# Eight unread products in the chunk scan, a later inverse, and four smaller moves, in a hybrid attention, RWKV-7 and ConvGLU block on eight cores

## The chip, the cores and the metric

The kernel runs on the 8 cores of one Trainium2 chip. The metric is the device time of the slowest core in microseconds (us): 444.93 us as the median of three runs (443.3, 444.93 and 446.5). Core n owns output tokens 128 n to 128 n + 127. There is no traffic between cores.

## The reference, cut to what matters

One layer on x of 1024 tokens by 1024 features, all in float32:

```python
xn = rms_norm(h, norm_mix_pre); p = xn @ w_in
y_att  = sink_window_attention(q, k, v, sinks)     # 8 heads of 64, chunks of 64, band of 2 chunks
y_rwkv = rwkv7_time_mix(p[..., 768:], ...)         # 8 heads of 64
#   S_t = S_{t-1} (diag(w_t) - kk_t^T (kk_t a_t)) + v_t^T k_t ;  y_t = S_t r_t
h = x + rms_norm(concat(y_att, y_rwkv) @ w_out, norm_mix_post)
u = conv3(rms_norm(h, norm_ffn_pre) @ w_up) + conv_b          # 2 x 2816 columns
y = h + rms_norm((gelu(gate) * val) @ w_down, norm_ffn_post)
```

The recurrence is a chain over all tokens. Each core therefore gets the 1024 tokens that end with its own 128 (zeros in front for the early cores) and computes keys, values and state for all of them, but queries, output projection and feed-forward for its own 128 tokens and a halo of 2 only.

## The kernel before, in words

**Stages.** (1) Up to about 190 us: x arrives in two halves of 512 tokens; each half is squared, summed over features by products with ones (`x_sums`), rooted and inverted (L1030, L1355) and projected by the nine key, value and decay units. A unit is a 128 by 1024 block of weights, split in a rounded part (`whi`, made by ACT, L1045) and a rest (`wlo`, made by POOL, L1794), so that three fp32r products (L493 to L495) give the precision of fp32. Half 0 is projected before its root is known and scaled afterwards by VectorE (`norm`, L1373). (2) About 195 to 292 us: the scan over 8 tiles of 128 tokens, each of two chunks. (3) About 292 to 311 us: output projection. (4) The second norm and the feed-forward over 22 blocks j of 128 hidden columns, each with two up units and one down unit, then the last norm and the store.

**The scan.** A list `SCAN` is written out once; TensorE, ScalarE and VectorE each walk it and issue what is theirs of each step, waiting on semaphores. For tile t with chunks n and n + 1, the order is: X n (state times key operand, L715), KV (L741), U n (solve with the inverse, L730), ROW_V of t + 1 (transposes, L614), STATE n (L750), MKA of t + 1 (the masked key product, L645), X n + 1, ROW_K, U n + 1, XV (L687), ROW_B, STATE n + 1, TXV (L704). ScalarE copies X, U, XV and the rows out of PSUM; VectorE masks MKA (L1567) and forms the next state in two instructions (L1593, L1596), on which the next X waits. The table `BESIDE` puts attention work between: SCORES (L799, and L802 for the halo) on TensorE, BIAS (L1604 to L1613) and HIGHEST (L1617 to L1620) on VectorE. The transposes ROW_V, ROW_K and ROW_B of some tiles reuse the bank of the scores and wait for BIAS: ROW_V 3 for BIAS 1, ROW_B 3 for BIAS 2, ROW_V 4 for BIAS 3.

**The inverse.** The triangular inverses of tiles 4 to 7 are computed by VectorE in 15 parts beside the scan of tiles 0 to 2 (L1500 and L1504; each part is two steps of elimination). Parts 0 to 2 come ahead of the scan. `INVERT_AT` places the others by (tile, half): half 0 follows the MKA step, half 1 the end of the tile. Behind part 14 two transposes (L1486, L1487) hand the result over. POOL spreads it (`expand`), and the step W 4 (L660) at the end of tile 3 reads it. W 4 stands in TensorE's order ahead of STATE 7, T21 4 (L674) and ROW_B 4.

**Second norm.** After the output projection ScalarE squares, TensorE sums (L450), ScalarE takes the root, VectorE forms h (L1740), ScalarE scales it into `xn2` (L1305), which the first up product (L988) reads feature block by feature block. VectorE squares h (L1743), which the second sum on TensorE (L450) reads. `keep_warm(7, 7)` (L786) puts seven 128x128x512 products without a reader between the first sum and the first up product.

**Feed-forward.** For each j ScalarE issues the gelu (L1312), the rounded part of the down weights (L1323), and the rounded part of the hidden block (L1325). POOL makes the rest of the weights (L1847) and VectorE the rest of the hidden block (L1774). Down products are L999. At the very end ScalarE squares the result (L1328) and takes one more root (L1330), behind VectorE's sum of the two halves (L1781).

Of the kernel before, what the change touches and what calls it, by code (L numbers as in the profile page):

```python
# [11 lines left out]
P = 128  # L12
CORES, SEQ, D, FF = 8, 1024, 1024, 2816
OWN = SEQ // CORES
HALF = 512
HALO = 2
OT = OWN + HALO
KT = D // P
# [3 lines left out]
PJ = FF // P  # L22
KEYS = 2 * P
WIN = 3 * CH
BATCH, BLK = 4, 32
BLOCKS = P // BLK
RAWS, SPLITS, DRAWS, FARS = 4, 2, 3, 8
# [42 lines left out]
def build(nc, a, out):  # L70
    with ExitStack() as ctx:
# [14 lines left out]
        bank = [banks[:, b, :] for b in range(8)]  # L86
# [71 lines left out]
        for h in range(2):  # L158
            at = [lo_at[h]]
# [79 lines left out]
        cc = [[sb(f"cc{n}{m}", [P, OWN], at=at) for m in range(2)] for n in range(2)]  # L239
        gated = [bank[4], bank[7]]  # L240
        fsq, ft, y = (sb(n, [P, 2, HALF], at=at) for n in ("fsq", "ft", "y"))
        fsum = sb("fsum", [P, 3], at=at)
        assert at[0] <= hi_at[1]


# [82 lines left out]
            return slice(HD * n, HD * n + HD)  # L328

        LAST = TILES - 1  # L330

# [4 lines left out]
        def solver_head(p, c):  # L338
# [2 lines left out]
        BY_HEAD = [(p, odd) for p in range(NP) for odd in range(2)]  # L341
        BY_SOLVER = [(p, odd) for p in (0, 2, 1, 3) for odd in range(2)]
        INVERT_FIRST = (0, 1, 2)
        INVERT_AT = {(0, 0): (3, 4), (0, 1): (5, 6), (1, 0): (7, 8), (1, 1): (9, 10), (2, 0): (11, 12), (2, 1): (13, 14)}
        BESIDE = {(0, 3): [("VALUES", 0)],
                  (1, 1): [("SCORES", 0)], (1, 2): [("BIAS", 0)], (1, 3): [("SCORES", 1)],
                  (2, 0): [("BIAS", 1)], (2, 1): [("SCORES", 2)], (2, 2): [("BIAS", 2)], (2, 3): [("SCORES", 3)],
                  (3, 0): [("BIAS", 3), ("HIGHEST", 0)], (3, 3): [("EXP", 0)],
                  (4, 0): [("SHARE", 0)], (4, 1): [("EXP", 1)], (4, 2): [("SHARE", 1)], (4, 3): [("PROBS", 0), ("EXP", 2), ("RT", 0)],
                  (5, 0): [("SHARE", 2)], (5, 1): [("PROBS", 1), ("EXP", 3)], (5, 2): [("MR_HALO", 0), ("SHARE", 3)], (5, 3): [("PROBS", 2), ("EXP", 4), ("RK", 0)],  # L350
                  (6, 0): [("SHARE", 4)], (6, 1): [("PROBS", 3)], (6, 2): [("PROBS", 4)], (6, 3): [("ATT", 0)]}
# [2 lines left out]
        for t in range(TILES):  # L354
            n, merge = 2 * t, BATCH < t + 1 < TILES
            inverse = lambda i: [("INVERT", j) for j in INVERT_AT.get((t, i), ())]
            beside = lambda i: BESIDE.get((t, i), [])
            if t < LAST:
                SCAN += [("X", n), ("KV", t)] + ([("W", t + 1)] if merge else []) + beside(0)
                SCAN += [("U", n), ("ROW_V", t + 1), ("STATE", n)] + ([("T21", t + 1)] if merge else [])  # L360
                SCAN += [("MKA", t + 1)] + beside(1) + inverse(0) + [("X", n + 1), ("ROW_K", t + 1)] + beside(2)
                SCAN += [("U", n + 1), ("XV", t + 1)]
                if t + 1 == BATCH:
                    SCAN += [("W", BATCH), ("STATE", n + 1), ("T21", BATCH), ("ROW_B", BATCH)] + beside(3)
                else:
                    SCAN += [("ROW_B", t + 1), ("STATE", n + 1)] + beside(3) + inverse(1)
                SCAN += [("TXV", t + 1)] if t + 1 < BATCH else []
            else:
                SCAN += [("X", n), ("KV", t), ("ATT", 1), ("Y", 0), ("U", n), ("MR", 0), ("STATE", n), ("MR", 1), ("X", n + 1),
                         ("Y", 1), ("U", n + 1), ("Y", 2), ("Y", 3)]  # L370
# [75 lines left out]
        def _(e):  # L446
# [31 lines left out]
            def long_projection(u, between={}):  # L478
# [11 lines left out]
                for k in range(KT):  # L490
                    if i == 0:
                        e.wait_ge(*((xlo_vec, k + 1) if h == 0 else (xlo_vec, KT + k // 2 + 1) if k % 2 else (xlo_pool, k // 2 + 1)))
                    e.matmul(bank[u % 4][:], hi[:, k, :], xhi[h][:, k, :], start=k == 0, stop=False)  # L493
                    e.matmul(bank[u % 4][:], hi[:, k, :], xlo[h][:, k, :], start=False, stop=False)  # L494
                    m = e.matmul(bank[u % 4][:], lo[:, k, :], xhi[h][:, k, :], start=False, stop=k == KT - 1)  # L495
                    if u == 1 and k == 3:
                        x_sums(0)
                    if k in between:
                        products_G(between[k])
# [281 lines left out]
            values_solved(0)  # L781


            def keep_warm(b, n):
                for _ in range(n):
                    e.matmul(bank[b][:], ident, wg2[:], start=True, stop=True)  # L786

            def keys_values():
                e.wait_ge(own_copied, 6)
# [109 lines left out]
            for step, t in SCAN:  # L899
# [17 lines left out]
                    values_seen(t)  # L917
                elif step == "TXV":
                    values_solved(t)
                elif step == "VALUES":  # L920
                    keys_values()
                elif step == "SCORES":
# [49 lines left out]
                output_projection(m_)  # L972
            e.wait_ge(m_squared, 3)
            sums(bank[3], msq, OT, m_summed)
            keep_warm(7, 7)


            def up(j, m_):
# [41 lines left out]
        def _(e):  # L1020
# [284 lines left out]
                e.activation(xn2[:, d, :], hT[:, d, :], ACT.Copy, scale=par[:, G_FFN + d:G_FFN + d + 1]).then_inc(xn2_made, 1)  # L1305
            e.wait_ge(h_summed, 1)
            e.activation(rstd[:, 1, 0:OT], bank[4][:, 0:OT], ACT.Sqrt, bias=par[:, EPS_:EPS_ + 1], scale=1.0 / D).then_inc(h_root, 1)
            for j in range(PJ):
                e.wait_ge(conv_made, 2 * j + 1)
                if j >= 2:  # L1310
                    e.wait_ge(hlo_made, j - 1)
                e.activation(gated[j % 2][:, 0:OWN], cc[j % 2][0][:], ACT.Gelu_apprx_tanh).then_inc(gelu_made, 1)  # L1312
                if j == 0:
                    for n in range(2):
                        e.wait_ge(h_turned, n + 1)
                        e.activation(htok[:, n, :], bank[5 + n][:], ACT.Copy).then_inc(h_kept, 1)
                e.wait_ge(d_raw[j % DRAWS], 16 * (j // DRAWS + 1))
                if j == 0:

                    e.wait_ge(y_gated, 2)  # L1320
                if j >= DRAWS:
                    e.wait_ge(down_used, j - DRAWS + 1)
                e.activation(dhi[j % DRAWS][:], draw[j % DRAWS][:], ACT.Copy).then_inc(dhi_made, 1)  # L1323
                e.wait_ge(hid_made, j + 1)
                e.activation(hhi[j % DRAWS][:], gated[j % 2][:, 0:OWN], ACT.Copy).then_inc(hhi_made, 1)  # L1325
            e.wait_ge(down_used, PJ)
            for n in range(2):
                e.activation(fsq[:, n, :], bank[5 + n][:], ACT.Square, accum_out=fsum[:, n:n + 1]).then_inc(f_squared, 1)  # L1328
# [613 lines left out]
```

## Time and profile before

| | |
|---|---|
| median of 3 runs | 444.93 us |
| the profiled execution | 444.57 us |
| its span, on the slowest core (3) | 442.8 us |
| spans of cores 0 to 7 | 441.0, 437.8, 437.3, 442.8, 442.2, 441.9, 437.8, 437.2 us |
| TensorE busy, core 3 | 385.9 us |
| VectorE busy | 309.5 us |
| ScalarE busy | 193.9 us |
| GpSimd (POOL) busy | 123.3 us |
| mean DMA rate | 142 GB/s |

The time of an execution is the slowest core's span and about 1.8 us around it. All times below are from the start of the span of core 3 unless another core is named.

### The profile page before, as it was taken

Reading aid. Unit: us, or ns where it says so; the run is one execution under the profiler, and the core shown is the slowest. Engines: PE = TensorE matmul, PEld = TensorE weight load, DVE = VectorE, ACT = ScalarE, POOL = GpSimd, SP = SyncE. Lnnn points to the kernel's source line nnn. Section 1 sums busy time; section 2 is a strip of 40 time slices with the busy share of each in tenths; the row PEclk is TensorE's granted clock in tenths of the full one; section 3 lists DMA queues with packets and bytes.
Section 4 is the critical chain, followed back from the end, with each engine's and each line's share of the span. In section 5 each row is a group of like instructions: output and inputs, shape, how many; then the busy total and the mean of one; then the engine's idle time right before and its main releaser. Section 6 shows DMA issues by size and latency. Waiting matters only on the chain.

```text
span 442.8 us, 11610 instructions; the slowest of 8 cores (437.2 to 442.8 us)
## 1 busy us (share of the span) xinstructions
PE 385.9 (87%) x4812; PEld 321.6 (73%) x4812; DVE 309.5 (70%) x791; ACT 193.9 (44%) x364; POOL 123.3 (28%) x92
## 2 busy tenths in 40 slices
PE   0889999799789988888686898999889999999992
PEld 0558677577567667776574777899589999999991
DVE  0875688889759999869589466316566666766773
ACT  2938555767224847435231576320342322322232
POOL 0424447424322000502101111000024544455442
PEclk9999999899999999899687999999999999999998
DMA  7993203122202243013300001039978999888311
GB/s 188 319 311 120 95 30 114 48 65 78 96 6 93 83 156 98 10 67 83 113 3 1 5 4 53 3 116 308 336 288 306 303 329 321 313 310 306 97 48 47
DMA packets 19636, 62.76 MB, mean 142 GB/s; under 512 B 2104, under 2 KB 3264, under 8 KB 19584
## 3 DMA queue, kind: packets, MB, share of 16 engines
q1 hardware_dynamic: 19584, 62.02, 42.4%
q8 instruction: 38, 0.62, 0.5%
q14 instruction: 14, 0.11, 0.1%
HBM read 61.49 MB, written 0.52 MB: 140 GB/s over the span
## 4 chain that ended last, share of the span: by engine, by line
PE 53%; DVE 30%; issue 7%; ACT 5%; DMA 3%; POOLq 1%; POOL 1%; SPq 0%; DVEq 0%; ACTq 0%
PE banks L988 17%; PE banks L999 6%; DVE s_outer L1500 3%; DVE s_Tblk L1504 3%; PE banks L954 3%; PE banks L614 3%; DMA s_xraw<-in_x 3%; PE banks L493 2%; PE banks L494 2%; PE banks L495 2%; DVE s_xraw L1359 2%; PE banks L750 2%; DVE s_xsq L1347 2%; PE banks L730 2%; PE banks L786 1%
## 5 line engine op out<-in xcount | busy, mean ns | idle before, releaser
L1847 POOL TENSOR_TENSOR s_wlo<-s_draw,s_whi 128x1024 fp32r<-128x1024 f32 x15 | 35.4, 2357 | 93.7 <-ACT s_whi L1323 93.7
L1794 POOL TENSOR_TENSOR s_wlo<-s_raw,s_whi 128x1024 fp32r<-128x1024 f32 x18 | 44.7, 2481 | 60.0 <-ACT s_whi L1045 59.9
L493 PE MATMUL banks<-s_xhi,s_whi 128*128 128x512 f32 x136 | 55.7, 409 | 2.8 <-DVE s_xlo L1368 2.2
L988 PEld LDWEIGHTS banks<-s_xn,s_far 128*128 128x128 f32 x448 | 52.3, 190 | 1.6 <-issue 0.5
L494 PE MATMUL banks<-s_xlo,s_whi 128*128 128x512 f32 x136 | 53.1, 391 | 0.0
L495 PE MATMUL banks<-s_xhi,s_wlo 128*128 128x512 f32 x136 | 53.1, 391 | 0.0
L988 PE MATMUL banks<-s_xn,s_far 128*128 128x130 f32 x448 | 52.6, 274 | 0.0
L493 PEld LDWEIGHTS banks<-s_xhi,s_whi 128*128 128x128 f32 x136 | 25.6, 188 | 14.1 <-issue 5.5
L988 PEld LDWEIGHTS banks<-s_xn,s_raw 128*128 128x128 f32 x256 | 29.7, 190 | 0.6
L988 PE MATMUL banks<-s_xn,s_raw 128*128 128x130 f32 x256 | 29.8, 274 | 0.0
L495 PEld LDWEIGHTS banks<-s_xhi,s_wlo 128*128 128x128 f32 x136 | 25.7, 189 | 5.6
L1312 ACT ACTIVATE banks<-s_cc 128x128 f32<-128x128 f32 x22 | 6.2, 282 | 53.7 <-DVE s_cc L1766 53.7
L494 PEld LDWEIGHTS banks<-s_xlo,s_whi 128*128 128x128 f32 x136 | 25.7, 189 | 5.0 <-issue 0.2
L526 PE MATMUL banks<-s_xraw,s_raw 128*128 128x131 f32 (+2 forms) x176 | 27.3, 313 | 2.0 <-DVE s_r_own L1456 2.0
L526 PEld LDWEIGHTS banks<-s_xraw,s_raw 128*128 128x128 f32 x176 | 24.2, 203 | 6.4 <-issue 5.6
L1054 ACT ACTIVATE s_pm<-banks,s_omu 128x512 f32<-128x512 f32 x18 | 12.3, 683 | 37.1 <-PE banks L495 35.3
L1760 DVE TENSOR_TENSOR banks<-banks,s_rstd 128x130 f32<-128x130 f32 x44 | 13.2, 300 | 16.9 <-PE banks L988 16.8
L1504 DVE TENSOR_TENSOR s_Tblk<-s_Tblk,s_outer 128x120 f32<-128x120 f32 (+27 forms) x118 | 24.7, 250 | 0.1
L1500 DVE TENSOR_TENSOR s_outer<-s_Tblk 128x120 f32<-128x120 f32 (+27 forms) x118 | 24.2, 243 | 0.2
L1836 POOL COPY s_Tfull<-s_Tt 32x256 f32<-32x256 f32 x24 | 11.2, 468 | 43.8 <-PE banks L730 23.5
L1045 ACT ACTIVATE s_whi<-s_raw 128x1024 fp32r<-128x1024 f32 x18 | 18.9, 1051 | 7.2 <-issue 5.0
L1847 POOL TENSOR_TENSOR s_dlo<-s_draw,s_dhi 128x1024 fp32r<-128x1024 f32 x7 | 16.5, 2357 | 18.8 <-ACT s_dhi L1323 18.8
(279 smaller groups left out, 845.1 us busy)
## 6 DMA issues: line engine op xcount, KB each, us to landing
s_raw<-in_units SPq DMA_DIRECT2D x49, 512.0 KB, 6.6
s_far<-in_units SPq DMA_DIRECT2D x32, 512.0 KB, 7.3
s_draw<-in_units SPq DMA_DIRECT2D x22, 512.0 KB, 5.8
s_xraw<-in_x SPq DMA_DIRECT2D x8, 512.0 KB, 12.9
s_table<-in_table SPq DMA_DIRECT2D x1, 768.0 KB, 5.1
s_x_own<-in_x SPq DMA_DIRECT2D x1, 520.0 KB, 3.7
s_gend<-in_gend SPq DMA_DIRECT2D x1, 512.0 KB, 14.1
out<-s_y SPq DMA_DIRECT2D x2, 256.0 KB, 2.1
```

The source lines that it names most:

```text
L493: e.matmul(bank[u % 4][:], hi[:, k, :], xhi[h][:, k, :], start=k == 0, stop=False)
L494: e.matmul(bank[u % 4][:], hi[:, k, :], xlo[h][:, k, :], start=False, stop=False)
L495: m = e.matmul(bank[u % 4][:], lo[:, k, :], xhi[h][:, k, :], start=False, stop=k == KT - 1)
L526: m = e.matmul(own_bank(n)[:, 0:cols.stop - cols.start], w[:, k, :], xraw[1][:, k, cols], start=k == 0, stop=k == KT - 1)
L614: m = e.transpose(dst[:, P * n:P * n + P], src, ident)
L988: m = e.matmul(bank[n % 4][:, 0:OT], w[:, k, :], xn2[:, k, :], start=k == 0, stop=k == KT - 1)
L999: m = e.matmul(bank[5 + n][:], left[j % DRAWS][:], right[j % DRAWS][:, HALF * n:HALF * n + HALF], start=j == 0 and part == 0, stop=j == PJ ...
L1045: e.activation(whi[u % SPLITS][:], slot(SPLIT[u])[:], ACT.Copy).then_inc(hi_made, 1)
L1500: inverse.add(e.tensor_tensor(product, Tblk[:, j + 1:, j:j + 1].to_broadcast([P, below, cols]), Tblk[:, j:j + 1, cs].to_broadcast([P, belo ...
L1504: inverse.add(e.tensor_tensor(Tblk[:, j + 1:, cs], Tblk[:, j + 1:, cs], product, ALU.add))
L1794: e.tensor_tensor(wlo[u % SPLITS][:], slot(SPLIT[u])[:], whi[u % SPLITS][:].bitcast(F32), ALU.subtract).then_inc(lo_made, 1)
L1847: e.tensor_tensor(dlo[j % DRAWS][:], draw[j % DRAWS][:], dhi[j % DRAWS][:].bitcast(F32), ALU.subtract).then_inc(dlo_made, 1)
```

## The change

Six edits. (a) After MKA and at the end of each tile, in tiles 0 to 3, TensorE issues a step WARM: one fp32 product of 128x128x256 into bank 0, which nothing reads. A product of fp32 is two records in the trace, so a chunk gets two records and the scan eight products. WARM waits for the copy of the rows that stood in bank 0. (b) Part 10 of the inverse moves from the end of tile 1 to after MKA in tile 2, parts 13 and 14 with the transposes from the end of tile 2 to after MKA in tile 3, and HIGHEST from the first to the second half of tile 3. (c) The sum of squares of x's first half moves from the fourth to the eighth feature block of unit 1. (d) `keep_warm(7, 7)` becomes `keep_warm(7, 4)`. (e) ScalarE rounds the down weights of block j ahead of the gelu of block j, those of block 21 ahead of the hidden block of 20. (f) After the last hidden block ScalarE takes a root of a constant into a spare cell, ahead of its wait for the last down product.

```diff
-        INVERT_AT = {(0, 0): (3, 4), (0, 1): (5, 6), (1, 0): (7, 8), (1, 1): (9, 10), (2, 0): (11, 12), (2, 1): (13, 14)}
+        INVERT_AT = {(0, 0): (3, 4), (0, 1): (5, 6), (1, 0): (7, 8), (1, 1): (9,), (2, 0): (10, 11), (2, 1): (12,), (3, 0): (13, 14)}
...
-                  (3, 0): [("BIAS", 3), ("HIGHEST", 0)], (3, 3): [("EXP", 0)],
+                  (3, 0): [("BIAS", 3)], (3, 2): [("HIGHEST", 0)], (3, 3): [("EXP", 0)],
...
-            beside = lambda i: BESIDE.get((t, i), [])
+            beside = lambda i: ([("WARM", 3 * t + 3 + (i + 1) // 2)] if t < BATCH and i % 2 else []) + BESIDE.get((t, i), [])
...
-                    if u == 1 and k == 3:
+                    if u == 1 and k == KT - 1:
                         x_sums(0)
...
-            def keep_warm(b, n):
+            def keep_warm(b, n, cols=HALF):
                 for _ in range(n):
-                    e.matmul(bank[b][:], ident, wg2[:], start=True, stop=True)
+                    e.matmul(bank[b][:, 0:cols], ident, wg2[:, 0:cols], start=True, stop=True)
...
+                elif step == "WARM":
+                    e.wait_ge(rows_kept, t)
+                    keep_warm(0, 1, KEYS)
...
-            keep_warm(7, 7)
+            keep_warm(7, 4)
...
+            def down_hi(j):
+                e.wait_ge(d_raw[j % DRAWS], 16 * (j // DRAWS + 1))
+                if j == 0:
+                    e.wait_ge(y_gated, 2)
+                if j >= DRAWS:
+                    e.wait_ge(down_used, j - DRAWS + 1)
+                e.activation(dhi[j % DRAWS][:], draw[j % DRAWS][:], ACT.Copy).then_inc(dhi_made, 1)
+
             for j in range(PJ):
+                if 0 < j < LATE:
+                    down_hi(j)
                 e.wait_ge(conv_made, 2 * j + 1)
...
                 if j == 0:
+                    down_hi(0)
+                if LATE <= j + 1 < PJ:
+                    down_hi(j + 1)
                 e.wait_ge(hid_made, j + 1)
                 e.activation(hhi[j % DRAWS][:], gated[j % 2][:, 0:OWN], ACT.Copy).then_inc(hhi_made, 1)
+            e.activation(fsum[0:8, 3:4], ones[0:8, 0:1], ACT.Sqrt)
             e.wait_ge(down_used, PJ)
```

`LATE` is `PJ - 1`, that is 21, and `fsum` gets a fourth column.

## Rows read from the trace of the kernel before

**Rows 1.** Busy time in stretches: stretch, length, engines with counts, PEclk, DMA, GB/s.

```profile
211.50:215.00 3.50, 0.05 (x2) 0.05 (x1) 3.47 (x18) 0.38 (x1) 0.00 (x0) 0.89 0.82 295
215.00:224.40 9.40, 9.40 (x168) 8.07 (x170) 4.68 (x21) 2.77 (x5) 2.00 (x4) 0.50 0.03 7
235.30:239.50 4.20, 0.03 (x1) 0.06 (x1) 4.17 (x5) 0.59 (x1) 0.65 (x2) 0.83 0.00 0
239.50:245.00 5.50, 5.37 (x90) 4.40 (x92) 3.11 (x11) 1.58 (x3) 0.92 (x3) 0.51 0.00 0
```

**Rows 2.** TensorE's timeline, core 3, scan: start, us, instruction, [idle before <-releaser].

```profile
214.95 1.12 PE L614 MATMUL banks<-s_cst,s_kbuf 128*128 128x128 f32 x4 [3.45 <-issue]
...
224.64 0.65 PE L614 MATMUL banks<-s_cst,s_vbuf 128*128 128x128 f32 x4
...
230.84 0.63 PE L614 MATMUL banks<-s_cst,s_bt 128*128 128x128 f32 x4 [1.07 <-DVE s_scbh L1607]
...
239.47 1.09 PE L614 MATMUL banks<-s_cst,s_vbuf 128*128 128x128 f32 x4 [4.19 <-DVE s_scbh L1607]
...
245.64 0.69 PE L660 MATMUL banks<-s_Tt,s_G 64*32 64x32 f32 x32
...
249.47 0.46 PE L715 MATMUL banks<-s_H,s_an 64*64 64x64 f32 x16
```

**Rows 3.** VectorE's timeline, core 3: first and last instructions of inverse parts.

```profile
222.41 0.44 DVE L1500 TENSOR_TENSOR s_outer<-s_Tblk 128x110 f32<-128x110 f32 x2
...
223.80 0.55 DVE L1604 TENSOR_TENSOR s_scb<-banks,s_table 128x384 f32<-128x384 f32 x1
...
232.92 0.33 DVE L1500 TENSOR_TENSOR s_outer<-s_Tblk 128x56 f32<-128x56 f32 x2
...
236.90 1.84 DVE L1487 STREAM_TRANSPOSE s_Tt<-s_Tblk 128x1024 f32<-128x1024 f32 x1
```

**Rows 4.** TensorE's timeline of core 2, the same two steps as Rows 2 begin with.

```profile
212.02 0.66 PE L614 MATMUL banks<-s_cst,s_kbuf 128*128 128x128 f32 x4 [1.27 <-issue]
...
219.95 0.63 PE L614 MATMUL banks<-s_cst,s_vbuf 128*128 128x128 f32 x4 [1.54 <-DVE s_scb L1604]
```

**Rows 5.** Waits of TensorE, 195 to 290 us, core 3: total, times, longest.

```profile
PE banks L715 <- DVE s_H L1596: 2.2, 4, 0.8
```

**Rows 6.** Timeline of the second norm, core 3.

```profile
313.63 6.17 PE L786 MATMUL banks<-s_wg,s_cst 128*128 128x512 f32 x14
...
317.03 2.46 ACT L1305 ACTIVATE s_xn<-s_hT,s_par 128x130 f32<-128x130 f32 x8 [2.83 <-DVE s_hT L1740]
...
318.76 1.31 DVE L1743 TENSOR_TENSOR s_msq<-s_hT 128x520 f32<-128x520 f32 x2
...
321.43 1.95 PE L450 MATMUL banks<-s_msq,s_cst 128*128 128x130 f32 x16
```

**Rows 7.** Timeline of the end, core 3.

```profile
431.65 2.35 POOL L1847 TENSOR_TENSOR s_wlo<-s_draw,s_whi 128x1024 fp32r<-128x1024 f32 x1 [1.97 <-ACT s_whi L1323]
...
432.53 0.29 DVE L1774 TENSOR_TENSOR s_hlo<-banks,s_hhi 128x128 fp32r<-128x128 f32 x1 [0.42 <-ACT s_hhi L1325]
...
434.06 0.50 PE L999 MATMUL banks<-s_whi,s_hhi 128*128 128x512 f32 x1 [1.48 <-POOL s_wlo L1847]
...
437.76 0.15 DVE L1781 TENSOR_TENSOR s_fsum<-s_fsum 128x1 f32<-128x1 f32 x1
438.34 0.29 ACT L1330 ACTIVATE s_fsum<-s_fsum,s_par 128x1 f32<-128x1 f32 x1
```

**Rows 8.** Timeline of the first projections, core 3.

```profile
26.99 1.96 PE L458 MATMUL banks<-s_xsq,s_cst 128*128 128x512 f32 x4 [2.05 <-DVE s_xsq L1351]
...
31.88 1.06 ACT L1045 ACTIVATE s_whi<-s_raw 128x1024 fp32r<-128x1024 f32 x1 [2.21 <-PE banks L495]
...
37.24 1.06 ACT L1045 ACTIVATE s_whi<-s_raw 128x1024 fp32r<-128x1024 f32 x1 [0.83 <-issue]
```

**Rows 9.** Busy time in a stretch of the feed-forward, columns as Rows 1.

```profile
350.00:400.00 50.00, 50.00 (x384) 47.31 (x383) 34.36 (x102) 15.46 (x30) 23.58 (x10) 1.00 0.93 319
```

More of the change, by code:

```diff
@@ L241, in build @@
         fsq, ft, y = (sb(n, [P, 2, HALF], at=at) for n in ("fsq", "ft", "y"))
-        fsum = sb("fsum", [P, 3], at=at)
+        fsum = sb("fsum", [P, 4], at=at)
         assert at[0] <= hi_at[1]
@@ L330, in build @@
         LAST = TILES - 1
+        LATE = PJ - 1
         def solver(odd, p):
@@ L1316, in _ @@
                         e.activation(htok[:, n, :], bank[5 + n][:], ACT.Copy).then_inc(h_kept, 1)
-                e.wait_ge(d_raw[j % DRAWS], 16 * (j // DRAWS + 1))
                 if j == 0:
[L1320 to L1323, printed above, removed]
+                    down_hi(0)
+                if LATE <= j + 1 < PJ:
+                    down_hi(j + 1)
                 e.wait_ge(hid_made, j + 1)
                 e.activation(hhi[j % DRAWS][:], gated[j % 2][:, 0:OWN], ACT.Copy).then_inc(hhi_made, 1)
+            e.activation(fsum[0:8, 3:4], ones[0:8, 0:1], ACT.Sqrt)
             e.wait_ge(down_used, PJ)
```

## The prediction, made before the kernel ran

> **What bounds the kernel now.** I began with the spans of the cores: 437.2 to 442.8 us, so core 3 sets the end and I read its rows. Then the chain of waits. In the feed-forward it is TensorE alone: in 350 to 400 us it is busy 50.00 of 50 us at full clock, while the DMA engines are busy 0.93 of the time [rows 9]. From the first up product on, all that counts is when TensorE begins and how it ends. The room is in the scan, at the second norm and in the last 10 us. So I read TensorE's timeline of the scan for idle time and the granted clock beside it.
>
> Three holes stand there on core 3 [rows 2]. The first is 3.45 us ahead of ROW_K 2, released by "issue", which is no semaphore that I can see. In that stretch the DMA moves 295 GB/s [rows 1]: four output weight units that SP sends off at the end of tile 0. I read it as TensorE's instructions arriving behind those units, and core 2 has the same hole at the same instruction with 1.27 us [rows 4]. The second is 1.07 us ahead of ROW_B 3, for BIAS 2. The third is 4.19 us ahead of ROW_V 4, for BIAS 3, which on VectorE stands behind parts 13 and 14 and the two transposes: 232.92 to 238.74, 5.8 us [rows 3]. After the first and the third the granted clock is 0.50, the 1.2 GHz level, for 9.4 and 5.5 us of work, TensorE busy without pause [rows 1]. A transpose group takes 1.1 us there against 0.65 [rows 2].
>
> **The change, part by part, on core 3.**
>
> Second norm (d). The idle products take 6.17 us for 14 records, 0.43 each [rows 6]. Six records fewer are 2.6 us, but then others are late: xn2 comes from 317.03 to 319.49, and VectorE's squares of h end at 320.07 [rows 6]. The four products end at 317.2, the first up product follows xn2 and ends near 319.8, and the second sum begins at about 320.1 in place of 321.5, the start of its step behind the pipelined up product. Everything behind it (root, convolution, gelu) hangs on this sum. **-1.45**. If only the up product gained and the sum did not, it would be 0; if all were gained, -2.6. I take the value between, since both rows that end it are there.
>
> The end (e, f). Down 21 begins at 434.06 and waited 1.48 us for POOL's weights, made 431.65 to 434.00 behind the rounding that stood behind gelu 21 [rows 7]. With the rounding ahead of hidden block 20, it runs at about 426.3, POOL ends near 429.7, and the next to be late is VectorE's rest of the hidden block, at 432.82 [rows 7]. So down 21 begins at 432.9: **-1.16**. The table load of the root moves under the wait for down 21, but the root itself waits for VectorE's sum, which ends at 437.91 against the root's start at 438.34 [rows 7]: **-0.39**, not the whole load. For e and f the bounds are 0 (a rounded block held back by its DMA) and -1.48 - 0.43. The earlier rounding of blocks 1 to 20 costs nothing as long as their units have landed; ScalarE is idle before each gelu, and if that cover went, each block would pay its late DMA. The six edits send no DMA of their own; SP's down units move earlier with POOL.
>
> First half of x (c). TensorE no longer idles 2.05 us for VectorE's sum [rows 8]. But the four k blocks now ahead of the sum take 2.7 us, so the root comes 0.5 us later, with it the scaling of unit 0, two squares of the second half, and then the rounding at 37.24 [rows 8]. That rounding now waits for TensorE 0.83 us and has 0.33 us of this left after the shift; it gains about 0.25. The rounding at 31.88 comes earlier but behind the root. From there the chain is ScalarE's and VectorE's. **-0.25**, between +0.5 (the root's delay goes through) and -2.05 (the hole is gained).
>
> Scan (a, b). One unread product is two records of half the width of those at L786, so 0.43 us at full clock and 0.85 at half [rows 6]. Products that fall before a wait of X for the state are covered: there are four such waits, 2.2 us in all, the longest 0.8 [rows 5]; the two of tile 0 and the first of tile 3 lie there, and the first of tile 1 lies ahead of the 3.45 us hole, whose end the DMA sets. Four are not covered, in 1 (second half), 2 (both) and 3 (second half). Now the stages. (i) The second product of tile 1 lies in the slow stretch; the clock is back at 224.4 in both, so ROW_V 3 comes about 0.55 later than 224.64. On core 2 ROW_V 3 waits 1.54 us for BIAS 1 [rows 4], and dropping part 10 ahead of it (1.39 us, 222.41 to 223.80 [rows 3]) gives that back; core 3 has no such wait. (ii) In tile 2 VectorE does parts 10 and 11 in place of 11 and 12, 0.25 us more, ahead of BIAS 2: ROW_B 3 moves from 230.84 to 231.6, and the first product of that tile goes under this wait. (iii) Second half: one product more, but BIAS 3 is now behind part 12 alone and ready at about 236. ROW_V 4 begins at 236.5 in place of 239.47: 3 us ahead. (iv) In tile 3 the 5.8 us of parts 13, 14 and transposes begin when MKA 4 is masked, 1.5 us behind the end of STATE 6 near 237.85, so at 239.3, and end at 245.0. TensorE has X 7, ROW_K 4, U 7 and XV 4 to do meanwhile, to about 240.9, and then W 4 waits 4.1 us. The hole has moved, not gone. W 4 begins at 245.1 against 245.64 [rows 2], but after a hole like that of 4.19 us the clock was down, where before it had just come back at 245. STATE 7, T21 4 and ROW_B 4 are behind W 4, and T21 also behind VectorE's copy of W, itself behind HIGHEST (1.1 us). At 1.2 GHz W 4, STATE 7 and T21 take 1.1, 1.0 and 1.1 in place of 0.65 each, ROW_B 1.1, and the last unread product 0.6 to 0.85. X 8 begins near 250.9 against 249.47 [rows 2]. **+1.4**. Bounds: a core without the slow first stretch (core 2) gains about 0.7; the worst is below under slower.
>
> Here a rule bears on (a). What the rows show: the granted clock was already falling within both long holes (means of 0.89 and 0.83 in them) and was 0.50 behind them [rows 1]. The Trainium skill, TensorE: Matmul & The Clock Gate, section Why this matters for your kernels, says to leave no idle gap between bursts, since a gap sends the clock down; by it an unread product ahead of a hole buys nothing, and the sum stays at +1.4.
>
> Sum: -1.45 - 1.16 - 0.39 - 0.25 + 1.4 = -1.85 us, from 444.57 of the profiled execution to **442.7 us**. Its median of the runs is 0.36 higher, which is inside what separates the three; I say 442.8.
>
> **The rivals.**
> 1. *The clock stays up or comes back sooner.* For: core 2 came through its hole of 1.27 us at full clock (0.66 for the transposes, not 1.1) [rows 4], so between 1.27 and 3.45 us lies an edge where more work could tip it. Against: TensorE was at 9.40 of 9.40 us in the slow stretch [rows 1] and that did not bring it back. Price: ROW_K 2 to ROW_V 3 is 9.69 us slow on core 3; on core 2, without its wait, 6.39 [rows 2, 4], so 3.3 us there, and 1.8 behind W 4. With the first alone 439.4, with both 437.6. The skill's same page, section Part 4: PE-mode transpose, says transposes don't keep the clock up as other products do; the scan is rich in transposes, so by that the unread ones would help. Chance 0.24.
> 2. *The unread products are all covered* and the moved wait is shorter than I think, W 4 some 1.5 us earlier: 441.3. Chance 0.14.
> 3. *Slower: W 4 begins tile 4 at the low clock and it stays down* as long as after the first hole, 9.4 us in place of 5.5 [rows 1]. Place: tile 4. Price: as above 3.3 us per such tile, scan +4.7, total 446.0. It decides from a scan loss of 3.25 us on, where the other gains are eaten. Chance 0.12.
> 4. *The gains behind 311 us don't arrive*, since the DMA, at 319 GB/s and 0.93 busy [rows 9], paces the feed-forward once TensorE starts earlier: 444.2 with the end kept out too. Against: TensorE never waits there. Chance 0.10.
>
> My forecast has 0.40. The range 438.8 to 446.0 leaves out the full win of rival 1 and more than the named price of rival 3. A measurement of this kernel tells about 1% (4.4 us) from no change. Faster by more than that (below 440.5): rival 1 and a little of 2, 0.27. Slower (above 449.4): the worst of 3, 0.06. Same: 0.67.
>
> **What would show it.** ROW_V 4 without a wait for BIAS 3, and W 4 with a wait of about 4 us released by VectorE's L1487; if W 4 waits under 2 us, (iv) is wrong. Granted clock 0.50 behind W 4; if it is 1.00, rival 1 holds. The hole of "issue" still there, some ten instructions earlier in program order. The second L450 within 0.2 us of VectorE's L1743. Down 21 released by L1774. The root at L1330 without a table load. In the feed-forward still about 4.95 us a block (38 records each, 384 in 50 us [rows 9]); more means rival 4.

## The result, and the profile after

The changed kernel takes 440.28 us, median of 12 runs, against 444.52 us for 12 runs of the kernel before on the same chips: a ratio of 0.989 (0.986 to 0.993), or 4.7 us less, between 3.3 and 6.1. Two more builds of the same kernel gave 0.987 (0.980 to 0.994) and 0.989 (0.985 to 0.994). The forecast was 442.8, and 438.8 to 446.0 as its range. So the time lies in the range, but the gain is 2.5 times the 1.85 us that the sum gave. (Each ratio leaves out the runs that a disturbance of a whole die had lengthened by some per cent; where too few were left, no ratio is given.)

The profiled execution took 441.65 us. Its page, two lines:

```profile
span 439.9 us, 11631 instructions; the slowest of 8 cores (432.6 to 439.9 us)
PE 52%; DVE 34%; issue 6%; ACT 5%; DMA 1%; DVEq 0%; SPq 0%; ACTq 0%
```

The second line is the chain of waits, its shares of the span. POOL, 1% of it before, is gone: that is the end, gone through below. The slowest core is 0 here and was 3 before. Cores differ by up to 5.4 us when they enter the scan, and the order changes from run to run, so from here on stages are compared as means over all cores, and rows are read for the shape of a stage only. Working from the timelines, each number is the mean over 8 cores of the difference of two instructions' starts (in the first row, of an end and a start), us. The scan ends here with the first product of the output stage (L940 before):

| stretch | before | after | built again, twice |
|---|---|---|---|
| end of the folded squares of x to the reciprocal for its second half | 28.82 | 27.00 | 26.92, 26.90 |
| start to XV 0, the entry into the scan | 193.78 | 192.23 | 190.81, 190.96 |
| scan: XV 0 to the end of the scan | 95.5 | 95.6 | 94.6, 94.9 |
| of it, ROW_V 2 to ROW_V 3 | 14.51 | 13.18 | 12.26, 12.48 |
| of it, ROW_B 3 to ROW_V 4 | 8.60 | 5.00 | 5.00, 5.00 |
| of it, ROW_V 4 to W 4 | 6.26 | 8.72 | 8.74, 8.73 |
| end of the scan to the first use of the second root (VectorE, L1760 before) | 32.62 | 31.42 | 31.42, 31.42 |
| from there to down 21 | 109.05 | 107.96 | 107.95, 107.96 |

TensorE's timeline of core 0 after, in the scan (start, us, instruction, idle before and releaser), to be held against [rows 2]:

```profile
208.46 0.44 PE L716 MATMUL banks<-s_H,s_an 64*64 64x64 f32 x10
211.44 0.49 PE L716 MATMUL banks<-s_H,s_an 64*64 64x64 f32 x6 [2.54 <-issue]
211.86 1.11 PE L615 MATMUL banks<-s_cst,s_kbuf 128*128 128x128 f32 x4
...
229.69 0.63 PE L615 MATMUL banks<-s_cst,s_bt 128*128 128x128 f32 x4 [0.71 <-DVE s_scbh L1620]
...
234.69 0.66 PE L615 MATMUL banks<-s_cst,s_vbuf 128*128 128x128 f32 x4
...
243.43 1.07 PE L661 MATMUL banks<-s_Tt,s_G 64*32 64x32 f32 x32 [4.14 <-DVE s_Tt L1500]
```

ROW_V 4 stands without a wait at 234.69. W 4 waits 4.14 us, released by the second transpose of parts 13 and 14, which VectorE's timeline shows ending at 243.38:

```profile
239.61 2.01 DVE L1499 STREAM_TRANSPOSE s_That<-s_Tblk 128x1024 f32<-128x1024 f32 x1
241.52 1.86 DVE L1500 STREAM_TRANSPOSE s_Tt<-s_Tblk 128x1024 f32<-128x1024 f32 x1
```

The same core by stretches (columns as [rows 1]): the slow stretch behind the hole of "issue", the stretch between, the wait of W 4, and what follows:

```profile
212.00:224.50 12.50, 12.50 (x196) 10.07 (x200) 3.71 (x13) 4.25 (x8) 2.00 (x4) 0.51 0.01 4
224.50:239.30 14.80, 13.93 (x360) 10.52 (x356) 11.96 (x55) 5.78 (x12) 0.00 (x0) 1.00 0.01 3
239.30:243.40 4.10, 0.00 (x0) 0.00 (x0) 4.05 (x7) 0.77 (x2) 0.00 (x0) 0.74 0.00 0
243.40:251.00 7.60, 6.65 (x142) 5.60 (x144) 3.02 (x10) 2.31 (x8) 3.33 (x8) 0.50 0.01 2
```

TensorE idles all of the third stretch and has a granted clock of 0.50 (1.2 GHz) in the fourth. Core 0 is also the one of the four with a hole of "issue" on which the clock stays low longest; cores 1, 3 and 5 are at full clock through tiles 0 to 2.

The second norm and the end on the same core, against [rows 6] and [rows 7]:

```profile
313.47 3.60 PE L787 MATMUL banks<-s_wg,s_cst 128*128 128x512 f32 x8
316.87 2.46 ACT L1309 ACTIVATE s_xn<-s_hT,s_par 128x130 f32<-128x130 f32 x8 [2.83 <-DVE s_hT L1753]
317.42 2.46 PE L992 MATMUL banks<-s_xn,s_far 128*128 128x130 f32 x16 [0.35 <-ACT s_xn L1309]
318.60 1.30 DVE L1756 TENSOR_TENSOR s_msq<-s_hT 128x520 f32<-128x520 f32 x2
319.96 0.38 PE L451 MATMUL banks<-s_msq,s_cst 128*128 128x130 f32 x1
```
```profile
425.96 2.35 POOL L1860 TENSOR_TENSOR s_wlo<-s_draw,s_whi 128x1024 fp32r<-128x1024 f32 x1 [0.46 <-ACT s_whi L1319]
...
431.08 1.28 ACT L1338 ACT_TABLE_LOAD   x1
431.17 0.29 DVE L1787 TENSOR_TENSOR s_hlo<-banks,s_hhi 128x128 fp32r<-128x128 f32 x1 [0.41 <-ACT s_hhi L1337]
431.60 0.47 PE L1003 MATMUL banks<-s_whi,s_hhi 128*128 128x512 f32 x1 [0.41 <-DVE s_hlo L1787]
...
435.27 0.15 DVE L1794 TENSOR_TENSOR s_fsum<-s_fsum 128x1 f32<-128x1 f32 x1
435.46 0.29 ACT L1343 ACTIVATE s_fsum<-s_fsum,s_par 128x1 f32<-128x1 f32 x1 [0.92 <-DVE s_fsum L1794]
```

The second sum begins 0.06 us behind the squares; before, it began 1.36 us behind them. POOL's last rest weights end at 428.31, 3.3 us ahead of down 21, which now follows VectorE's rest of the hidden block. The table is loaded at 431.08, beside TensorE, and the root follows its sum by 0.04 us.

### The profile page after: what moved, and what is told of

It reads as the page before. It is cut to its first block, busy times and chain, and to the rows that moved or that the text cites. A ratio compares the mean times of both kernels' runs of the same rounds, so it can differ in the third digit from the quotient of the medians.

```text
span 439.9 us, 11631 instructions; the slowest of 8 cores (432.6 to 439.9 us)
## 1 busy us (share of the span) xinstructions
PE 388.0 (88%) x4822; PEld 321.5 (73%) x4822; DVE 309.6 (70%) x791; ACT 193.0 (44%) x365; POOL 123.6 (28%) x92
## 4 chain that ended last, share of the span: by engine, by line
PE 52%; DVE 34%; issue 6%; ACT 5%; DMA 1%; DVEq 0%; SPq 0%; ACTq 0%
PE banks L992 17%; PE banks L1003 6%; DVE s_outer L1513 4%; DVE s_Tblk L1517 3%; PE banks L958 3%; PE banks L615 3%; PE banks L527 2%; DVE s_xsq L1360 2%; PE banks L751 2%; DVE s_xraw L1372 2%; PE banks L494 2%; PE banks L731 2%; DMA s_xraw<-in_x 1%; PE banks L495 1%; PE banks L496 1%
## 5 line engine op out<-in xcount | busy, mean ns | idle before, releaser
L1058 ACT ACTIVATE s_pm<-banks,s_omu 128x512 f32<-128x512 f32 x18 | 12.3, 681 | 39.5 <-PE banks L496 34.0
L1773 DVE TENSOR_TENSOR banks<-banks,s_rstd 128x130 f32<-128x130 f32 x44 | 13.2, 300 | 16.9 <-PE banks L992 16.9
L1849 POOL COPY s_Tfull<-s_Tt 32x256 f32<-32x256 f32 x24 | 11.4, 476 | 47.4 <-DVE s_Tt L1500 27.2
L1337 ACT ACTIVATE s_hhi<-banks 128x128 fp32r<-128x128 f32 x22 | 6.1, 277 | 38.5 <-DVE banks L1783 38.5
L1860 POOL TENSOR_TENSOR s_dlo<-s_draw,s_dhi 128x1024 fp32r<-128x1024 f32 x7 | 16.5, 2364 | 16.0 <-ACT s_dhi L1319 16.0
## 6 DMA issues: line engine op xcount, KB each, us to landing
s_xraw<-in_x SPq DMA_DIRECT2D x8, 512.0 KB, 14.1
s_gend<-in_gend SPq DMA_DIRECT2D x1, 512.0 KB, 13.2
```

The costliest lines, as they stand in the source:

```text
L1773: v.add(e.tensor_tensor(b[:, 0:OT], b[:, 0:OT], rstd[:, 1, 0:OT], ALU.mult))
L1860: e.tensor_tensor(dlo[j % DRAWS][:], draw[j % DRAWS][:], dhi[j % DRAWS][:].bitcast(F32), ALU.subtract).then_inc(dlo_made, 1)
```

## The experiments

Three theories run through the experiments. Each expectation letters its own theories A and B, so these three go by name. The theory of the early sum: the gain that the forecast lacks is in (c), which I priced from one core that kept its clock. The theory of the unread products: they keep the clock up in the scan. The theory of the units, about the hole of "issue": it belongs to the four output weight units that are on their way then. The rivals are that (b) brings the gain in the scan, and that the differences in the scan are scatter.

**The change again, and a third time.**

> The changed kernel unaltered, as the yardstick for the three beside it. All theories: about 4.5 us under the kernel before; W 4 waits 4.1 us for VectorE's transposes on every core and the clock is at the 1.2 GHz level behind it for some 10 us.

> The changed kernel unaltered, on the chip of these three. All theories: 1.0 to 1.3% under the kernel before; W 4 waits 4.1 us.

Measured 440.14 us, 0.987 (0.980 to 0.994), and 0.989 (0.985 to 0.994). The stretch behind the folded squares repeats within 0.1 us, the entry into the scan within 1.4. ROW_V 2 to ROW_V 3 was 13.18, 12.26 and 12.48: that stage scatters by 0.9 between executions of one kernel, and a single profile doesn't settle its price.

**Without the unread products.**

```
-            beside = lambda i: ([("WARM", ...)] if t < BATCH and i % 2 else []) + BESIDE.get((t, i), [])
+            beside = lambda i: BESIDE.get((t, i), [])
```

> The changed kernel without the eight unread products. Theory A (they pay for nothing, about half of them lie on TensorE's path): about 1.5 us faster than the changed kernel, W 4 some 0.9 us earlier, W 4's wait and the slow clock behind it unchanged. Theory B (they carry the clock over the hole of tile 1 and shorten the slow stretches): 1 to 3 us slower, with a slow stretch after the first hole on more cores than with them.

Measured 0.984 (0.976 to 0.993), against 0.987 for the change beside it: the ratios don't part the two, so neither theory of the expectation is borne out by the time. The stages differ, though. ROW_B 3 to ROW_V 4 is 4.38 in place of 5.00 and ROW_B 4 to X 8 is 1.02 in place of 1.87: two of the uncovered products at 0.6 and 0.85. ROW_V 2 to ROW_V 3 is 14.1 in place of 12.3 to 13.2. The clock is 0.50 behind W 4 as before.

**Twice the unread products.**

```
-                    keep_warm(0, 1, KEYS)
+                    keep_warm(0, 2, KEYS)
```

> The changed kernel with two products for each one that nobody reads (16 in the scan). Theory A: 2.5 to 4 us slower than the changed kernel, since 0.43 us (0.85 at the low clock) is added at each place and the covers of 0.8 us are used up. Theory B: no slower, or faster, with shorter stretches at the low clock.

Measured 443.42 us, 0.993 (0.988 to 0.999), against 0.987 for the change beside it. By these ratios eight more products take back about half of the gain, 2.8 us, though the interval overlaps that of the change. ROW_B 4 to X 8 grows again, to 2.72. No further gain in tile 1 answers it: ROW_V 2 to ROW_V 3 is 12.8.

**The sum of x early again** (the change without (c)).

```
-                    if u == 1 and k == KT - 1:
+                    if u == 1 and k == 3:
```

> The changed kernel with the sum of squares of x's first half back at the fourth feature block. My step (c) priced the move at -0.25 us. Theory A: this kernel is 0.25 us slower, nothing to see. Theory B (the two profiles have the root of x's second half 2.1 us apart on the mean of the cores, so the move is worth more): 1 to 1.5 us slower, with ScalarE's rounding of the fifth weight unit waiting 0.8 us again.

Measured 441.69 us, 0.991 (0.988 to 0.995). The ratios don't part it from the whole change (0.987), but the stage that (c) touches does. From the end of the folded squares to the reciprocal for the second half of x it takes 29.43 us, the kernel before 28.82, the change 26.90 to 27.00. So (c) is worth 1.8 to 2.5 us at this point, where the sum had 0.25. Why is in the rows. The start in stretches of 2 us (columns as [rows 1]), first the kernel before, core 0; then the kernel after, core 0; then this one, core 1:

```profile
24.00:26.00 2.00, 0.00 (x0) 0.00 (x0) 1.97 (x2) 0.18 (x1) 1.32 (x1) 0.92 0.94 292
26.00:28.00 2.00, 1.26 (x2) 0.78 (x3) 0.59 (x1) 0.00 (x0) 0.00 (x0) 0.50 1.03 348
28.00:30.00 2.00, 2.00 (x4) 0.73 (x3) 0.00 (x0) 0.00 (x0) 0.00 (x0) 0.50 1.04 376
```
```profile
24.00:26.00 2.00, 1.98 (x9) 1.31 (x7) 1.97 (x2) 0.00 (x0) 0.93 (x1) 1.00 0.96 300
26.00:28.00 2.00, 1.65 (x5) 0.87 (x5) 0.21 (x1) 0.00 (x0) 0.00 (x0) 1.00 1.01 324
28.00:30.00 2.00, 2.00 (x10) 1.50 (x9) 0.93 (x1) 1.64 (x2) 0.00 (x0) 1.00 1.06 357
```
```profile
24.00:26.00 2.00, 0.00 (x0) 0.00 (x0) 1.97 (x2) 0.00 (x0) 0.97 (x1) 0.91 0.96 288
26.00:28.00 2.00, 1.61 (x2) 0.84 (x3) 0.25 (x1) 0.00 (x0) 0.00 (x0) 0.50 1.01 317
28.00:30.00 2.00, 2.00 (x4) 0.73 (x3) 0.00 (x0) 0.00 (x0) 0.00 (x0) 0.50 1.01 364
```

With the early sum TensorE does nothing from 24 to 26 while VectorE adds up the squares, and its clock is 0.50 from 26 on. With the late one it has the products of unit 1 to do there and stays at 1.00. What this does to the sum stands in TensorE's and ScalarE's timelines, before, core 0:

```profile
26.73 3.75 PE L458 MATMUL banks<-s_xsq,s_cst 128*128 128x512 f32 x4 [3.05 <-DVE s_xsq L1351]
...
30.52 0.69 ACT L1030 ACTIVATE s_rstd<-banks,s_par 128x512 f32<-128x512 f32 x1 [6.34 <-PE banks L458]
34.41 1.06 ACT L1045 ACTIVATE s_whi<-s_raw 128x1024 fp32r<-128x1024 f32 x1 [3.20 <-PE banks L495]
```

before, core 5, with a hole just as long:

```profile
26.65 1.95 PE L458 MATMUL banks<-s_xsq,s_cst 128*128 128x512 f32 x4 [3.05 <-DVE s_xsq L1351]
```

and after, core 0:

```profile
26.36 1.95 PE L459 MATMUL banks<-s_xsq,s_cst 128*128 128x512 f32 x4 [0.37 <-DVE s_xsq L1364]
...
28.35 0.69 ACT L1034 ACTIVATE s_rstd<-banks,s_par 128x512 f32<-128x512 f32 x1 [4.59 <-PE banks L459]
28.93 1.05 ACT L1049 ACTIVATE s_whi<-s_raw 128x1024 fp32r<-128x1024 f32 x1
```

Two things come together. First, the four k blocks fit into the hole: on six of eight cores the sum still begins 0.15 us behind the folded squares, so the root is not late there at all (on cores 3 and 4 the sum begins 0.55 and 1.00 us behind them), and the rounding of unit 3 follows it by 0.58 us, where it waited for the products of unit 1 before (2.9 us behind the root on core 3 [rows 8]). On the cores that kept their clock in the kernel before (1, 3, 5 and 7) the stretch is 27.9 us, and 26.9 on most cores after: 1.0 us. Second, the other four (0, 2, 4 and 6) had the sum at 0.50, 2.7 to 3.75 us in place of 1.95, and their stretch is 29.3 to 30.7: there it is 2.4 to 3.8 us. With the sum early again six of eight cores lose the clock, and with it late none of the 24 of the change, its repeat and the kernel without the eight. The theory of the early sum is shown for this stage, by edit and by row.

**The move of the inverse parts alone** (the kernel before with (b)).

```
-        INVERT_AT = {..., (1, 1): (9, 10), (2, 0): (11, 12), (2, 1): (13, 14)}
+        INVERT_AT = {..., (1, 1): (9,), (2, 0): (10, 11), (2, 1): (12,), (3, 0): (13, 14)}
-                  (3, 0): [("BIAS", 3), ("HIGHEST", 0)], (3, 3): [("EXP", 0)],
+                  (3, 0): [("BIAS", 3)], (3, 2): [("HIGHEST", 0)], (3, 3): [("EXP", 0)],
```

> The kernel before with edit (b) alone: the parts of the inverse and HIGHEST later. Theory A (the hole only moves from ROW_V 4 to W 4, as my step iv has it): ROW_V 3 without a wait, ROW_V 4 some 4 us earlier, W 4 with a wait of 4 us or a little more, X 8 between 0.5 us earlier and 1.5 us later counted from the start of the scan; total within 1 us of the kernel before. Theory B (b is where the gain over the forecast lies): 2 us or more faster.

Measured 0.999 (0.994 to 1.004): no gain that the runs resolve, though the interval alone would leave room for 2.8 us. ROW_B 3 to ROW_V 4 falls from 8.60 to 4.37, and ROW_V 4 to W 4 rises from 6.26 to 8.74, W 4 to ROW_B 4 from 3.37 to 3.86, ROW_B 4 to X 8 from 0.56 to 1.02, and from there to X 10 from 9.59 to 10.43. Of 4.2 us, 4.3 come back. The hole has moved, with the slow clock behind it. So the stages that the move touches net to nothing, which speaks against (b) as the source. (The whole scan takes 93.6 us in this profile against 95.5; 1.3 of the 1.9 us lie in ROW_V 2 to ROW_V 3, the stage that scatters.)

**The output weight units later** (the change, with SP sending the four units eight state steps later).

```
-            e.wait_ge(state_out, 2)
+            e.wait_ge(state_out, 10)
             for n in OUTS[:RAWS]:
```

> The changed kernel with the four output weight units sent off after ten state steps in place of two. Theory A (the hole of tile 1, released by nothing in the trace, is TensorE's instructions behind these 2 MB): the hole of 1.4 to 2.5 us in X 3 is gone on every core and so is the slow clock behind it; start of the scan to ROW_V 3 about 24 us on every core; 1 to 2 us faster. Theory B (the hole has another cause): it stays in tile 1; no change. A hole may come back at the new place of the units, near tile 5.

One run, 442.4 us, so no ratio. ROW_V 2 to ROW_K 2 is 3.71 on every core: no hole of "issue" in tile 1 at all. The slow clock didn't go with it everywhere, as the expectation had it: cores 1, 4, 6 and 7 still stand at 0.50 for 3.4 to 6.8 us in tile 1, and take 12.6 to 13.2 us from ROW_V 2 to ROW_V 3 where the others take 11.4. So this hole is not the only way to lose the clock there. And TensorE, core 1, in tile 5:

```profile
261.93 0.43 PE L847 MATMUL banks<-s_RTh,s_kbuf 128*64 128x4 f32 x5
264.59 0.48 PE L847 MATMUL banks<-s_RTh,s_kbuf 128*64 128x4 f32 x3 [2.23 <-issue]
```

The hole follows the units: 1.25, 2.23 and 1.07 us on cores 0, 1 and 3, at this one instruction. The theory of the units holds as far as it ties the hole to them.

What TensorE waits for stands in the profile of the kernel before, among the DMA queues: packets, MB, share of the 16 DMA engines, first over the whole span of core 3, then from 212.4 to 215.0 us.

```profile
q8 instruction: 38, 0.62, 0.5%
```
```profile
q8 instruction: 1, 0.02, 2.2%
```

Queue 8 carries 38 packets of the kind "instruction", 16 KB each. The profile doesn't name the engine that it serves, but one packet comes to 253 of TensorE's 9624 records (products and weight loads), and no other engine has nearly as many. In the hole of core 3, from 211.50 to 214.95 us, one of them begins at 212.47 and has landed at 213.40, and TensorE goes on 1.55 us later. It is the same in every hole of "issue" of 1 us or more in the scan, of which this document's profiles have 57: TensorE's next product begins behind the landing of such a packet, by 1.2 to 1.6 us in 56 of them and by 0.7 in one. For the place in tile 1, that packet begins 6.4 to 11.1 us behind the packet before it where the four units are sent together then. With the units sent later or one by one (the last two experiments below among them), it begins 3.8 to 6.7 us behind, lands 1.7 to 3.9 us ahead of the place, and there is no hole.

**Products into the hole ahead of W 4** (the change, with nine more unread 128x128x256 products there).

```
+                SCAN += [("FILL", 14), ("W", BATCH), ...]
...
+                elif step == "FILL":
+                    e.wait_ge(rows_kept, t)
+                    keep_warm(0, 9, KEYS)
```

> The changed kernel with nine unread products of 128x128x256 ahead of W 4, inside the hole of 4.1 us. Theory A (the idle time of the hole is what drops the clock): granted clock 1.00 from there on, W 4 to X 8 3.9 us in place of 5.9, X 8 to X 10 9.5 in place of 10.5; 2 to 3 us faster, W 4 itself not later by more than 0.3. Theory B (unread products don't count for the clock): slow stretch as before and no gain.

Measured 439.13 us, 0.986 (0.980 to 0.993). TensorE's timeline, core 3:

```profile
231.75 4.15 PE L787 MATMUL banks<-s_wg,s_cst 128*128 128x256 f32 x18
236.08 0.69 PE L661 MATMUL banks<-s_Tt,s_G 64*32 64x32 f32 x32 [0.18 <-DVE s_Tt L1503]
...
239.95 0.60 PE L787 MATMUL banks<-s_wg,s_cst 128*128 128x256 f32 x2
```

and its busy time in stretches from ahead of W 4 on:

```profile
236.00:240.30 4.30, 2.82 (x86) 2.40 (x86) 2.54 (x11) 0.90 (x3) 3.36 (x8) 1.00 0.01 4
240.30:248.00 7.70, 7.32 (x253) 6.15 (x252) 5.24 (x14) 5.63 (x17) 0.58 (x2) 1.00 0.02 5
```

W 4 takes 0.69 us in place of 1.07, and the clock is 1.00 behind it on seven of eight cores; in the changed kernel every core is at 0.50 there for about 10 us. W 4 to X 10 shrinks from 16.2 to 16.5 us in the three profiles of the change to 13.9, some 2.4 us for nothing but unread products in idle time. W 4 hardly waits for them: ROW_V 4 to W 4 is 8.87 against 8.72. The gain is read from this stage alone; the ratio of the whole kernel, 0.986, is not apart from the change's 0.987 to 0.989.

**The same fill without the eight unread products**, and **with the units late as well**.

> The changed kernel with the nine products ahead of W 4 and without the eight. Theory A (the eight are worth their place only in tile 1, where they keep the clock up or bring it back behind the hole of the DMA): start of the scan to ROW_V 3 about 28 us, 2 us more than in r7_fill_hole, but 1.5 us less from ROW_V 3 to X 8; total within 1 us of r7_fill_hole. Theory B (the eight cost and give nothing): 1.5 to 2 us faster than r7_fill_hole.

> Late units, the nine products ahead of W 4, and none of the eight unread products. Theory A (the eight are only worth something where a hole of the DMA or of VectorE is near, and both are cared for here): the fastest of the four, 4 us under the changed kernel, both slow stretches gone. Theory B (the eight keep the clock up in the thin parts of tiles 0 to 3 by themselves): slow stretches in tiles 1 to 3 come back and it is no faster than the run with all three.

The first: 0.985 (0.981 to 0.989), beside 0.986 with the eight. So the eight neither give nor cost anything that the ratios resolve. The second is left with one run, 439.8 us, and no interval; its hole of "issue" is again in tile 5, on five cores, 1.3 to 2.6 us.

**The fill, and the units one by one.**

```
-            e.wait_ge(state_out, 2)
-            for n in OUTS[:RAWS]:
+            for i, n in enumerate(OUTS[:RAWS]):
+                e.wait_ge(state_out, 2 + 3 * i)
                 load(n)
```

> The changed kernel with the nine unread products ahead of W 4 and the four output weight units sent one by one, after 2, 5, 8 and 11 state steps. Theory A (TensorE's instructions wait behind these units, so one unit of 0.5 MB at a time makes a hole of at most 0.6 us): no hole of issue over 1 us in the scan on any core, no slow stretch longer than that of r7_fill_hole on any core, 1 us faster than r7_fill_hole. Theory B (four small holes cost as much as one): the same time as r7_fill_hole.

> Both of the above: units one by one, nine products ahead of W 4, none of the eight. Theory A: with no hole left in tile 1 the eight have nothing to carry, and this is the fastest of the four, 1 us under r9_spread_fill. Theory B (the thin work of tile 1 loses the clock even without a hole, as cores 4, 6 and 7 of r6_late_units did): slow stretches in tile 1 on most cores and slower than r9_spread_fill by 1 us or more.

The first gives 0.980 (0.976 to 0.984), from two runs of 436.0 and 436.3 us: it beats both kernels, and the changed one beside it (0.989, 0.985 to 0.994) by 4 us. No core has a wait of "issue" of 1 us or more in the scan. TensorE, core 2, at the place of the old hole:

```profile
211.27 0.46 PE L716 MATMUL banks<-s_H,s_an 64*64 64x64 f32 x16
211.67 0.66 PE L615 MATMUL banks<-s_cst,s_kbuf 128*128 128x128 f32 x4
212.25 0.51 PE L731 MATMUL banks<-s_X,s_Tfull 64*64 64x64 f32 x10
```

The scan takes 92.1 us on average against 95.6. The second is the same without the eight: one run, 434.6 us, and no interval. Whether the eight are worth keeping in this kernel stays open.

## Why the prediction was right or wrong

The time lies in the range, but the range is kinder than the sum: it was drawn down to 438.8 for the first rival, which brought only a part of what the sum lacked. Two terms miss by more than 1 us each, both to the pessimistic side: (c), and the scan.

**(c), the step that failed most plainly**: -0.25 forecast, -1.8 measured from before to after (28.82 to 27.00), and -2.4 against the change with the sum early. My own bound, -2.05 ("the hole is gained"), was nearer. Two things were wrong. The root was to come 0.5 us later, since the four k blocks at 2.7 us outlast core 3's hole of 2.05. Counted from the folded squares it does so only on cores 3 and 4, by 0.3 us on core 3; on the others the hole, up to 3.05 us, takes the blocks in. And even on core 3 the stage is 0.7 us shorter, so the saved wait of the roundings, priced at 0.25 us net of the late root, was worth more. And I never looked at the granted clock of the other cores at 26 to 30 us, where four of eight stand at 0.50. The mean entry into the scan is 1.55 us earlier in the profiled execution, and 2.97 and 2.82 in the repeats.

**(d)**: -1.45 forecast, -1.20 measured (32.62 to 31.42). The sum begins within 0.1 us of the squares, as promised.

**(e)**: -1.16 forecast, -1.09 measured (109.05 to 107.96). Down 21 is released by VectorE's rest of the hidden block, as promised.

**(f)**: -0.39 forecast. The root trailed VectorE's sum by 0.43 us [rows 7] and now does by 0.04. From down 21's first product to the root it is 3.86 us after and 4.28 before [rows 7]. No table load stands at the root.

**(a, b), the scan**: +1.4 forecast, 0 measured: +0.1, -0.9 and -0.6 in the three profiles of the change. Step by step:
- (ii) was right: ROW_V 3 to ROW_B 3 grew by 0.2 us, as forecast (6.31 to 6.52).
- (iii) was right: ROW_V 4 without a wait, 3.6 us gained where I had 3.
- (iv) was right in its wait and its releaser: 4.1 us, and a clock of 0.50 behind on all cores. Up to X 8 its price was right as well: W 4 to X 8 grew by 1.96 us, forecast 1.97. But the sum stopped at X 8 and the slow clock didn't: X 8 to X 10 grew from 9.59 to 10.60, 1.0 us that the forecast put at nothing. The rule that I cited from the Trainium skill, TensorE: Matmul & The Clock Gate, section Why this matters for your kernels, agrees with the trace here: with the eight products ahead of this hole the clock was 0.50 behind it on all eight cores, with nine products inside it 1.00 on seven.
- (i) was the step of the scan that failed. ROW_V 3 was to come 0.55 us later, and ROW_V 2 to ROW_V 3 became 1.3 to 2.25 us shorter. In the profiled execution this 1.9 us less than forecast, the 1.0 us more behind X 8 and 0.6 us less ahead of ROW_V 2 and behind X 10 together turn +1.4 into about 0. There the unread products did something else than I said. TensorE's holes of "issue" of 1 us or more in tile 1 stand on all eight cores in each of four kernels without the eight products (the kernel before, it with (b) alone, the change without them, and that with the fill: 32 cores of 32), and in five executions with them (the change three times, with the sum early, and with the fill) on 14 of 40. The mean of ROW_V 2 to ROW_V 3 over the first four is 13.6 us (12.6 to 14.5), over the five 12.6 (11.6 to 13.2). That is 1.1 us for eight products, and they pay for it with 0.6 and 0.85 at the two places above, so the net is near nil, as the fill with and without the eight says too (0.986, 0.985).
- What the hole is: it stands at one place of the instruction stream. Without unread products it is at the first instruction of ROW_K 2; with them it is 6 TensorE records earlier, and with twice as many 12 records earlier. Ahead of it lie three unread products of two records each, or six. I had said some ten. Counted from the start of the program it is the same record each time, the 1971st MATMUL record of TensorE, in all kernels that have the hole in tile 1. A place fixed by count, a hole that comes and goes with the weight units, and an instruction packet that lands 1.2 to 1.6 us ahead of its end show instructions that arrive late. The Trainium skill, Runtime: NRT & Kernel Launch, section Instruction fetch mechanics, has each engine refilled by its own DMA queue in blocks of 16 KiB, or 256 instructions, at a cost that is mostly hidden. The queue and the size agree with the trace (38 packets, 0.62 MB, for 9624 records); the cost here is 1.2 to 3.9 us in the open. What stays argued is what holds the packet back among the units' packets, since no row shows when it was asked for. Why the unread products leave fewer cores with the hole is argued as well: TensorE reaches the place later by their 1.3 us. On the cores without a hole in the three profiles of the change the record begins 1.3 to 1.9 us behind the landing too, so the packet comes just in time there.

**The rivals.** The first, a clock that stays up, came true in part of its first half (ROW_V 2 to ROW_V 3 is 1.3 to 2.25 us shorter, priced 3.3, some of it scatter): in tiles 0 to 2 a core is at 0.50 for 8.2 us on average before and 3.4 after. This goes with fewer holes rather than with products that hold the clock through one: core 0, with a hole of 2.54 us, has the eight products and is slow for 13.7 us. Its second half was wrong: from X 6 on, about the hole and W 4, each core is slow for 10.2 us after, 8.0 on average before. Its 439.4 is near the measured 440.3, but by another route, since the larger part of what the sum lacked is (c). The second (all covered, 441.3) fails by the two stages at 0.6 and 0.85. The third (slower) was right that the clock stays low into tile 4, but that tile lost 1.0 us by it (X 8 to X 10) where the rival had 3.3. The fourth fails: 350 to 400 us on core 0 after is

```profile
350.00:400.00 50.00, 50.00 (x384) 47.26 (x383) 34.24 (x101) 15.24 (x31) 23.88 (x11) 1.00 0.99 330
```

384 records as before, and the down products of successive blocks begin 4.98 us apart in both kernels, though the DMA engines are at 0.99 against 0.93 [rows 9].

**The balance.** By mean starts, -1.55 ahead of the scan, +0.1 in it, -1.2, -1.1 and -0.4 behind it are -4.1 us, which fits the gain of 3.3 to 6.1. The two repeats start down 21 6.2 and 5.75 us earlier than the kernel before, the profiled execution 3.74, so one profile's mean is itself good to some 2.5 us, and the split between head and scan is no finer than that. How much of the scan's 1.4 us is due to the eight products stays open for the same reason.

## What to carry to other kernels

Price a wait from all cores, and with the granted clock behind it: the same hole left half of the cores at full clock and took 1.4 to 2.8 us more from the others. An idle stretch of TensorE that can't be removed is best filled with products that nobody reads, up to the end of the wait and not ahead of it; here nine of them took some 2.4 us off the stage behind the wait. A bulk prefetch whose data is needed much later should be sent piece by piece, since without the eight unread products TensorE stood for 1.2 to 3.9 us while four units sent together were on their way, and not at all at that place when they went one after another.

## What the runs showed of the hardware

- A hole with no semaphore behind it, of 1 to 4 us, sits at one fixed instruction of TensorE and moves with the count of the instructions ahead of it. It appears while the four output weight units are on their way, and ends 1.2 to 1.6 us (once 0.7) behind the landing of a 16 KB packet of the kind "instruction". With the units sent together the packet of that place begins 6.4 to 11.1 us behind the one before, otherwise 3.8 to 6.7 us.
- The length of a hole alone didn't decide the clock: at the start of the kernel before, holes of 3.05 us ended in 0.50 on cores 0 and 4 and in 1.00 on core 5, one of 2.59 in 0.50 on core 6 and one of 2.68 in 1.00 on core 1.
- Unread fp32 products over the full array held it at 1.00 through a wait of 4 us on seven of eight cores; the same kind ahead of the wait did so on none.
- At 0.50 the products of the first sum take 3.75 us against 1.96, a W group 1.07 against 0.69.
